# A mixing step that opens with the scores: attention scores, largest score and exponentials ahead of the weight products

## The chip, the cores and the metric

One core of one Trainium2 chip runs the whole program. The time is device time in microseconds from start to end of the program; lower is better. The engines are TensorE (PE), VectorE (DVE), ScalarE (ACT), GpSimd (POOL) and SyncE (SP), which issues most DMAs. Each runs its own list of instructions in order, and semaphores order the lists against each other.

## The reference, cut to what matters

Two layers over 2048 tokens of width 1024, in float32. Each layer mixes and then runs a mixture of experts. The change touches the mixing alone.

```
for l in range(DEPTH):
    h = rms_norm(x, norm_mix[l])
    proj = jnp.einsum('bsd,de->bse', h, w_in[l])
    q_a, k_a, v_a, u_b, q_c, k_c, v_c, g_c = jnp.split(proj, IN_SPLITS, axis=-1)
    y_a = sliding_window_sink_attention(q_a, k_a, v_a, q_norm[l], k_norm[l], sinks[l])
    y_b = multiscale_pool(u_b, pool_w[l], pool_scale[l])
    y_c = retention(q_c, k_c, v_c, g_c, pos)
    mix = jnp.concatenate([y_a, y_b, y_c], axis=-1)
    x = x + jnp.einsum('bse,ed->bsd', mix, w_out[l])
    x = x + moe_ffn(rms_norm(x, norm_ffn[l]), router_w, router_b, w_gate[l], w_up[l], w_down[l])
```

The attention has 8 query heads and 2 key heads of 64, normalises q and k, looks at the current and the last chunk of 64 tokens and adds a sink to each softmax. The retention part turns q and k by position (rotary rows) and carries a state from chunk to chunk.

## The kernel before

The mixing phase runs over 16 tiles of 128 tokens, as 18 steps, s = 0 to 17. Each step is a pipeline of three stages: the front takes tile s to q, k and the other columns in normalised form, the back does attention, retention, pooling and output projection of tile s - 1, and the tail routes tile s - 2 to experts. The steps are written out by hand for every engine, in the function `step` of each engine's block; nothing but that order and the semaphores decides what runs when.

**PE.** The products of the input weights for later tiles are cut into pieces and are filled in between the steps of the attention: `fill(0)` to `fill(7)`. In steps 2 to 13 (`FACTORED`) a fill is a `factor(j)`, four matmuls of 128x512 with one block of weights; seven of them give two tiles' columns (L1882). In step 1, and in 14 and 15, fills are halves of plain products (`whole`, L1853). Before, a step's order is: fills 0 and 1; the scores (L2042 attention, L2050 retention, L2054 state); fills 2, 3, 4; router products of the tail (L1958); the sums for the norm (`sumsq`, L1903); state and values of the retention (L2076, L2083); the turn of u (L1781); fill 5; the turn of the probabilities (L1781); fill 6; values (L2117); fill 7; and the output projection in two halves k = 0, 1 (L1947), with the rank matmuls (L1924, L1925) between them. The scores wait for `qkr_turned`, for free banks and for the last step's copies.

**DVE.** At a step's end `turn_of` (L1244, L1248) transposes the normalised x of tile s + 3, `add_x` (L1370) adds the two halves of the projection to x, `qkr_turn` (L1327 to L1332) transposes q, k and the rotated rows as they come back from a round trip through memory, and, in odd steps, `add_blocks` (L1356 to L1361) makes sums of blocks of x for the factored products, which `factor(2)` waits for. The next step begins with `qk_sums` (L1289 on: squares of q and k, inverse roots, and `h2n`, the normalised row for the experts, L1341), then a column addition (`finish_columns`, L1283), the largest score (L1425 to L1441), the turn of the router's x (`h2T_in`, L1380), the softmax (L1455 to L1463), and the scaled q and k (`qk_scaled`). After that it waits for PE's L2083 and does state, norm and routing. `choose`, in step 14, picks the expert that runs first.

**ACT.** A step begins with the square of the new x (L1048) and the tanh of the gate (L1003); then it copies product columns out of the banks (`partial_columns` L945 in factored steps, `whole_columns` L938 in the others), computes the exponentials (L1015, L1017) and `sumsq_front(s + 3)` (L928), the squares of the x pieces of tile s + 3, which SyncE has loaded. Later it sends q, k and rotated rows to memory (L962) and fetches them back turned in pieces (L968).

**SP.** In a factored step SP waits for each `prod_done` and then loads the block of weights that goes into the freed one of four slots (`load_block`, L560, 1 MB). Behind the first of these it stores the last tile's `h2n` (L593), loads the rotary rows (L597) and the tile's x (L478). At the step's end come the x pieces (L490), the store of the new x (L566) and its reload in pieces for the router (L572).

**POOL.** It multiplies the gate (L740) and rotates q and k (L751 to L763) once DVE's norm (`z_ready`) is there, does the pooling, and stores the table of slots (L812).

## Time and profile before

| | before |
|---|---|
| median of 3 runs | 3066.25 us (3060.61 to 3069.91) |
| the profiled execution | 3064.36 us |
| its span, first to last instruction | 3062.1 us |
| PE busy | 3005.1 us, 98% |
| DVE busy | 1440.2 us, 47% |
| POOL busy | 1096.4 us, 36% |
| ACT busy | 569.7 us, 19% |
| mixing phases | about 0 to 790 and 1545 to 2310 us |

PE is busy nearly all the time, so a reader looks for the places where it is not, and for what ended the wait there. In a list in order of time each row gives the start, the time taken, engine, line and operation; a bracket at the end is idle time of that engine just before, with what ended it. A matmul of float32 is recorded twice, so x16 is eight matmuls.

### The profile page before, as it was taken

What the parts mean: (1) busy time and instruction counts of PE and PEld (TensorE: products, weight loads), DVE (VectorE), ACT (ScalarE), POOL (GpSimd) and SP (SyncE); (2) the same over time, 40 slices, a digit from 0 to 9 for tenths busy, and PEclk for the clock granted to TensorE, in tenths of its full rate; (3) what the DMA queues carried; (4) which work ended last, traced back from release to release, by engine and by line L of the source; (5) the groups of instructions that cost most, each with busy time, mean ns of one, the idle gap of its engine ahead of it and who ended that gap; (6) DMA issues with size and microseconds to landing.
All of it is one profiled execution on the core that took longest, in us unless ns stands there. A gap on an engine that the chain in (4) does not pass through costs nothing.

```text
span 3062.1 us, 53087 instructions
## 1 busy us (share of the span) xinstructions
PE 3005.1 (98%) x17860; PEld 2130.7 (70%) x17860; DVE 1440.2 (47%) x4206; ACT 569.7 (19%) x1810; POOL 1096.4 (36%) x1370
## 2 busy tenths in 40 slices
PE   8999999999999999999999999999999999999998
PEld 4455545555799999888744455545558999998887
DVE  5577777767322222211155777777673222221211
ACT  2222222322111111101122222222221111111101
POOL 2133233223255555423222332233233555553322
PEclk9999999999999999999999999999999999999999
DMA  8767777764698999999976677767646989999996
GB/s 332 267 238 269 267 240 256 267 232 163 224 305 300 315 327 328 345 353 345 332 260 211 236 261 274 255 232 277 226 165 240 299 297 325 327 320 351 352 350 222
DMA packets 270050, 856.28 MB, mean 280 GB/s; under 512 B 70704, under 2 KB 138288, under 8 KB 210864
## 3 DMA queue, kind: packets, MB, share of 16 engines
q1 hardware_dynamic: 201344, 733.80, 64.5%
q0 software_dynamic: 46112, 77.70, 10.9%
q10 hardware_dynamic: 22320, 41.33, 4.4%
q8 instruction: 147, 2.41, 0.3%
q14 instruction: 127, 1.04, 0.1%
HBM read 738.61 MB, written 115.22 MB: 279 GB/s over the span
## 4 chain that ended last, share of the span: by engine, by line
PE 84%; DVE 7%; DMA 3%; DVEq 2%; issue 2%; ACT 1%; another core or an unknown queue 1%; SPq 1%; ACTq 0%; POOL 0%; POOLq 0%
PE bank L2188 31%; PE bank L1882 17%; PE bank L1947 13%; PE bank L2228 9%; PE bank L2218 7%; PE bank L1781 1%; PE bank L1853 1%; DVE arena L1273 1%; PE bank L2117 1%; PE bank L2083 1%; DMA wt<-arena 1%; PE bank L2042 1%; ACT arena L1015 1%; DMA out<-arena 1%
## 5 line engine op out<-in xcount | busy, mean ns | idle before, releaser
L2188 PEld LDWEIGHTS bank<-arena,wts 128*128 128x128 f32 x8192 | 987.8, 191 | 26.9 <-issue 24.1
L2188 PE MATMUL bank<-arena,wts 128*128 128x128 f32 (+7 forms) x8192 | 999.2, 283 | 6.1 <-issue 5.2
L1882 PE MATMUL bank<-wts 128*128 128x512 f32 x1056 | 471.6, 598 | 1.1 <-DVE wts L1283 0.4
L1947 PE MATMUL bank<-wts,arena 128*128 128x512 f32 x1024 | 453.7, 595 | 1.1 <-ACT arena L1096 1.1
L1756 DVE TENSOR_TENSOR arena<-arena,bank 128x128 f32<-128x128 f32 (+6 forms) x64 | 19.2, 300 | 926.1 <-ACT arena L1165 888.6
L1882 PEld LDWEIGHTS bank<-wts 128*128 128x128 f32 x1056 | 194.9, 190 | 229.8 <-issue 218.6
L850 POOL DMA_INDIRECT arena<-hrows,arena x288 | 290.1, 1007 | 167.4 <-issue 159.7
L1947 PEld LDWEIGHTS bank<-wts,arena 128*128 128x128 f32 x1024 | 189.4, 190 | 215.5 <-issue 213.7
L740 POOL TENSOR_TENSOR arena<-arena 128x256 f32<-128x256 f32 x32 | 25.0, 781 | 843.8 <-DVEq L1491 843.8
L876 POOL DMA_INDIRECT out<-arena x176 | 275.3, 1564 | 54.8 <-issue 54.8
L2228 PE MATMUL bank<-arena,wts 128*128 128x135 f32 (+6 forms) x2176 | 280.1, 289 | 0.0
L2228 PEld LDWEIGHTS bank<-arena,wts 128*128 128x128 f32 x2176 | 276.7, 190 | 0.0
L1853 PE MATMUL bank<-wts,arena 128*128 128x512 f32 x512 | 232.0, 607 | 2.9 <-DMA wts<-in_w_in 1.8
L2218 PE MATMUL bank<-wts,arena 128*128 128x512 f32 x480 | 212.8, 596 | 3.3 <-DVE arena L1756 3.3
L830 POOL TENSOR_TENSOR arena<-tab,quarter 128x5 int32<-128x5 int32 (+2 forms) x62 | 21.0, 338 | 491.2 <-DMA out<-arena 446.7
L1853 PEld LDWEIGHTS bank<-wts,arena 128*128 128x128 f32 x512 | 97.6, 195 | 117.6 <-issue 114.8
L2218 PEld LDWEIGHTS bank<-wts,arena 128*128 128x128 f32 x480 | 89.5, 191 | 105.8 <-issue 105.8
L1165 ACT ACTIVATE arena<-bank 128x256 f32<-128x256 f32 (+6 forms) x64 | 25.7, 402 | 712.1 <-PE bank L2188 669.5
L1153 ACT ACTIVATE arena<-arena,tab 128x256 f32<-128x256 f32 x176 | 73.9, 495 | 324.2 <-DVEq L1745 277.1
L1717 DVE STREAM_TRANSPOSE arena<-arena 128x256 f32<-128x256 f32 x276 | 122.7, 444 | 16.9 <-issue 0.2
L1882 PE MATMUL bank<-wts,arena 128*128 128x512 f32 x288 | 127.5, 592 | 0.0
L1744 DVE STREAM_TRANSPOSE arena<-bank 128x480 f32<-128x480 f32 (+3 forms) x102 | 57.5, 615 | 117.0 <-PE bank L2228 101.8
(281 smaller groups left out, 3064.8 us busy)
## 6 DMA issues: line engine op xcount, KB each, us to landing
wts<-in_w_gate SPq DMA_DIRECT2D x128, 1024.0 KB
wts<-in_w_up SPq DMA_DIRECT2D x128, 1024.0 KB
wts<-in_w_down SPq DMA_DIRECT2D x128, 1024.0 KB
wts<-wt SPq DMA_DIRECT2D x96, 1024.0 KB, 5.9
wts<-in_w_in SPq DMA_DIRECT2D x88, 1024.0 KB, 7.6
qkr_rows<-arena ACTq DMA_DIRECT2D x30, 640.0 KB, 3.3
arena<-qkr_rows ACTq DMA_DIRECT2D x120, 160.0 KB
hrows<-arena SPq DMA_DIRECT2D x36, 512.0 KB, 3.4
```

The lines of the kernel that those rows point to most:

```text
L850: e.indirect_dma_start(xg[b][:, g * PIECE:(g + 1) * PIECE], None, hpieces, bass.IndirectOffsetOnAxis(ap=piece[:, i, g:g + 1].bitcast(U32), ...
L876: e.indirect_dma_start(opieces, bass.IndirectOffsetOnAxis(ap=piece[:, i, g:g + 1].bitcast(U32), axis=0), ysb[b][:, g * PIECE:(g + 1) * PIE ...
L1015: a(pr[:, k, g], (bC, bD)[k][:, g * P:(g + 1) * P], ACT.Exp, bias=stat[:, 16 + n:17 + n], scale=1.0, accum_out=stat[:, 24 + n:25 + n])
L1153: a(y, y, ACT.Copy, scale=tab[:, i, g, 1:2].bitcast(F32)).then_inc(y_scaled, 1)
L1717: v.transpose(windows(xT_all[b], g * step, DC, 32 * GMAX, 32), x_piece)
L1744: v.transpose(y[:, 3 * k:3 * k + m], windows(bk, 0, m, w, w))
L1853: i = mm(bIP[n % 2][:, :], hT[:, d], weights, start=(d == 0), stop=(d == DC - 1))
L1882: i = mm(bIP[j in (1, 3, 6)][:, :], own[:, d], ring[k % SLOTS][:, d], start=(d == 0 and j in (0, 1, 3)), stop=(d == 3), skip_group_check=True)
L1947: i = mm(bIP[k][:, :], dT[o][:, d - 4] if d in (4, 5) else mixT[:, d], wout[:, d, 512 * k:512 * k + 512], start=(n == 0), stop=(n == DC - 1))
L2188: return mm(gu_at(f, k, w), lhs, xT[:, d, 0:w], start=start, stop=(d == DC - 1), skip_group_check=True)
L2218: j = mm((bF, bIP0)[k][:, :], hTm[:, f, 0:w], columns[:, 2 * k:2 * k + 2], start=(f == 0), stop=(f == FC - 1))
L2228: j = mm(dst, lhs, hTm[:, f, 0:w], start=(f == 0 and d % 3 == 0), stop=(f == FC - 1), skip_group_check=True)
```

## The change

On PE, steps 1 to 15 begin with the scores, and fills 0 and 1 come behind them. On DVE, `qkr_turn` stands ahead of both `add_x`; the step then begins with the largest score, then (steps 14 and 15) `norm_2`, then (even steps) `add_blocks` of the step before, the column addition, the softmax and `h2T_in`; `qk_sums` comes behind these. On ACT the exponentials and `sumsq_front` come right behind the first `partial_columns`, with a drain between them; the second `partial_columns`, and in step 1 the copy of columns (2, 0), stand behind them. On SP, in factored steps, the store of h2n, the rotary rows and x come behind the load that follows product 3; in the other steps they stay.

```diff
 (SP)
+                    def rows_through():
...
+                            e.dma_start(hrows[rows(s - 2), :], h2n if s <= TILES else hq).then_inc(h_stored, 16)
...
+                            e.dma_start(rt[b].rearrange("p n h d -> p (n h d)"), rot_d[rows(s), :]).then_inc(rt_full[b], 16)
...
+                                load_x(xr[b], xr_full[b], s)
                     if s in FACTORED:
                         wait_alone(e, prod_done, prod_of(l, s, 0))
                         load_block((s - 2) * 7 + SLOTS)
...
+                    else:
+                        rows_through()
...
                             load_block((s - 2) * 7 + j + SLOTS)
+                            if j == 3:
+                                rows_through()
 (ACT)
-                    if s in FACTORED:
-                        partial_columns(s, 0)
-                        partial_columns(s, 1)
-                    if s == 1:
-                        whole_columns(2, 0)
-                    if back:
+                    def exponentials():
...
+                    if s in FACTORED:
+                        partial_columns(s, 0)
+                    if back:
+                        exponentials()
+                        e.drain()
                         if s + 3 < TILES:
                             sumsq_front(s + 3)
+                    if s in FACTORED:
+                        partial_columns(s, 1)
+                    if s == 1:
+                        whole_columns(2, 0)
                     if s == 1:
                         whole_columns(2, 1)
 (DVE)
-                    if front and back:
-                        qk_sums(s)
-                    if s in FACTORED:
-                        finish_columns(s, 0)
-                    if back:
+                    def largest():
...
+                    if back and s < TILES:
+                        largest()
+                        if s >= LATE:
+                            norm_2(s - 1)
+                        if s % 2 == 0 and s < 13:
+                            add_blocks(s - 1)
+                        if s in FACTORED:
+                            finish_columns(s, 0)
+                        softmax()
+                        if tail:
+                            h2T_in()
+                    if front and back:
+                        qk_sums(s)
...
                     if back and s < TILES - 1:
+                        if s < TILES - 1:
+                            qkr_turn(s)
                         add_x(s, o, 0)
                         if s == TILES - 2:
                             choose()
                         add_x(s, o, 1)
-                        qkr_turn(s)
-                        if s % 2 and s < 12:
-                            add_blocks(s)
-                        if s + 1 >= LATE:
-                            norm_2(s)
 (PE)
+                    if back and s < TILES:
+                        scores()
                     if s == 0:
                         whole(0, 0)
...
                     fill(0)
                     fill(1)
                     if s == TILES:
                         project(t0 - 1, b, 1, (0, 4))
+                    if s == TILES:
+                        scores()
```

What stands in a row on PE at the opening of step 1, before (bank and arena are PSUM and SBUF; L1903 is the last `sumsq` of step 0, x8 is two fills):

```order
L1903 MATMUL bank<-arena,cst 32x4 x4
L1853 MATMUL bank<-wts,arena 128x512 x8
L2042 MATMUL bank<-arena 128x128 x8
L2050 MATMUL bank<-arena 128x128 x4
L2054 MATMUL bank<-arena 128x64 x4
L1853 MATMUL bank<-wts,arena 128x512 x12
L1903 MATMUL bank<-arena,cst 32x4 x4
```

and after:

```order
L1922 MATMUL bank<-arena,cst 32x4 x4
L2042 MATMUL bank<-arena 128x128 x8
L2050 MATMUL bank<-arena 128x128 x4
L2054 MATMUL bank<-arena 128x64 x4
L1872 MATMUL bank<-wts,arena 128x512 x20
L1922 MATMUL bank<-arena,cst 32x4 x4
```

The two fills (8 matmuls) have moved behind the scores; the other steps move in the same way.

ACT in the same step, before (L1003 the tanh, L938 the copy of columns (2, 0) and later (2, 1), L1015 and L1017 the exponentials, L928 the squares for tile 4):

```order
L1003 ACTIVATE arena<-arena 128x256
L938 ACTIVATE arena<-bank 128x512
L1015 ACTIVATE arena,stat<-bank,stat 128x128 x8
L1017 ACTIVATE stat<-stat 128x8
L928 ACTIVATE arena<-arena 128x256 x4
L938 ACTIVATE arena<-bank 128x512
```

and after:

```order
L1010 ACTIVATE arena<-arena 128x256
L1017 ACTIVATE arena,stat<-bank,stat 128x128 x8
L1019 ACTIVATE stat<-stat 128x8
L935 ACTIVATE arena<-arena 128x256 x4
L945 ACTIVATE arena<-bank 128x512 x2
```

The copy of columns (2, 0) has moved behind the squares.

DVE from the end of an odd step into an even one, before (L1248 the turn of x, L1370 the two additions, L1327 to L1332 the turning of q, k and the rotated rows, L1356 to L1361 the block sums, L1289 the squares of q and k):

```order
L1248 STREAM_TRANSPOSE wts<-arena 128x4x4x32 x2
L1370 TENSOR_TENSOR arena<-arena,bank 128x512 x2
L1327 STREAM_TRANSPOSE arena<-arena 128x2x2x32 x2
L1329 STREAM_TRANSPOSE arena<-arena 128x2x4x32 x2
L1331 TENSOR_SCALAR arena<-arena,qgs 128x4x64
L1332 STREAM_TRANSPOSE arena<-arena 128x4x4x32
L1356 TENSOR_TENSOR wts<-wts 128x512
L1357 TENSOR_TENSOR wts<-wts 128x512
L1359 TENSOR_TENSOR wts<-wts 128x512
L1361 TENSOR_TENSOR wts<-wts 128x512
L1289 TENSOR_TENSOR arena<-arena 128x640
```

and after (L1433 to L1449 is the largest score, L1367 the first block sum):

```order
L1259 STREAM_TRANSPOSE wts<-arena 128x4x4x32 x2
L1338 STREAM_TRANSPOSE arena<-arena 128x2x2x32 x2
L1340 STREAM_TRANSPOSE arena<-arena 128x2x4x32 x2
L1342 TENSOR_SCALAR arena<-arena,qgs 128x4x64
L1343 STREAM_TRANSPOSE arena<-arena 128x4x4x32
L1381 TENSOR_TENSOR arena<-arena,bank 128x512 x2
L1433 TENSOR_TENSOR arena<-bank,cst 128x2x128 x2
L1443 TENSOR_REDUCE stat<-bank 128x4 x2
L1446 TENSOR_TENSOR stat<-stat,par 128x8
L1448 TENSOR_SCALAR stat<-stat 128x8
L1449 TENSOR_TENSOR stat<-par,stat 128x8
L1367 TENSOR_TENSOR wts<-wts 128x512
```

The turning has moved ahead of the additions, and the largest score ahead of the block sums and of the squares.

## Rows read from the trace of the kernel before

**Rows 1.** Stages: window, length, busy PE, PEld, DVE, ACT, POOL; clock; DMA
```profile
150.00:660.00 510.00, 509.46 (x2177) 256.93 (x2177) 383.09 (x1210) 129.78 (x464) 155.37 (x277) 1.00 0.73 257
```

**Rows 2.** Order of time, PE, opening of step 6: start, us, line, operation
```profile
308.78 7.03 PE L1882 MATMUL bank<-wts,arena 128*128 128x512 f32 x16
315.74 1.16 PE L2042 MATMUL bank<-arena 64*128 64x128 f32 x16
...
317.67 10.69 PE L1882 MATMUL bank<-wts 128*128 128x512 f32 x24
```

**Rows 3.** Order of time, DVE, end of step 5 to opening of step 7
```profile
305.12 0.67 DVE L1248 STREAM_TRANSPOSE arena<-arena 128x512 f32<-128x512 f32 x1
...
308.98 0.69 DVE L1370 TENSOR_TENSOR arena<-arena,bank 128x512 f32<-128x512 f32 x1 [2.32 <-PE bank L1947]
...
310.81 0.35 DVE L1331 TENSOR_SCALAR arena<-arena,qgs 128x256 f32<-128x256 f32 x1
...
311.91 0.69 DVE L1356 TENSOR_TENSOR wts<-wts,arena 128x512 f32<-128x512 f32 x1
...
321.09 0.75 DVE L1425 TENSOR_TENSOR arena<-bank,cst 128x256 f32<-128x256 f32 x2
...
323.92 1.25 DVE L1380 STREAM_TRANSPOSE wts<-wts 128x1024 f32<-128x1024 f32 x1
...
330.42 0.29 DVE L1470 TENSOR_TENSOR arena<-bank,arena 128x128 f32<-128x128 f32 x1 [0.70 <-PE bank L2083]
...
350.24 1.23 DVE L1244 STREAM_TRANSPOSE wts<-arena 128x1024 f32<-128x1024 f32 x1
...
354.19 0.69 DVE L1370 TENSOR_TENSOR arena<-arena,bank 128x512 f32<-128x512 f32 x1 [1.85 <-PE bank L1947]
```

**Rows 4.** DMA queue of ACT, packets, MB and share, 351 to 352 us
```profile
q10 hardware_dynamic: 5, 0.00, 1.3%
```

**Rows 5.** Rotary rows, L597, 250 to 700 us: issue to landing
```profile
DMA to landing us min/median/max: 3.2/4.3/6.2
```

**Rows 6.** Order of time, POOL, step 6: the rotation begins
```profile
336.87 0.72 POOL L751 TENSOR_TENSOR arena<-arena 128x256 f32<-128x256 f32 x1
```

**Rows 7.** Order of time, step 1 of the first layer: PE, DVE, ACT
```profile
73.14 7.13 PE L1853 MATMUL bank<-wts,arena 128*128 128x512 f32 x16
...
75.45 0.70 DVE L1332 STREAM_TRANSPOSE arena<-arena 128x512 f32<-128x512 f32 x1
...
91.79 0.37 ACT L1015 ACTIVATE arena<-bank,stat 128x128 f32<-128x128 f32 x1 [10.87 <-DVEq L1442]
...
95.89 0.42 ACT L928 ACTIVATE arena<-arena 128x256 bf16<-128x256 f32 x1 [1.10 <-DMA arena<-in_x]
...
97.65 0.29 PE L1903 MATMUL bank<-arena,cst 128*32 128x4 f32 x8 [4.94 <-ACT arena L928]
```

**Rows 8.** Order of time, step 1 of the second layer: PE, DVE
```profile
1600.24 7.13 PE L1853 MATMUL bank<-wts,arena 128*128 128x512 f32 x16
...
1601.30 0.52 DVE L1331 TENSOR_SCALAR arena<-arena,qgs 128x256 f32<-128x256 f32 x1
...
1609.02 1.25 DVE L1244 STREAM_TRANSPOSE arena<-arena 128x1024 f32<-128x1024 f32 x1
...
1623.21 0.25 PE L1903 MATMUL bank<-arena,cst 128*32 128x4 f32 x8 [3.40 <-ACT arena L928]
```

**Rows 9.** Stages, just behind that wait; columns as in rows 1
```profile
1624.60:1628.00 3.40, 3.40 (x9) 1.85 (x9) 2.23 (x12) 0.89 (x4) 0.00 (x0) 0.50 0.96 405
```

**Rows 10.** Order of time, step 14 of the first layer: PE, DVE
```profile
686.60 1.09 PE L1781 MATMUL bank<-cst,arena 128*128 128x128 f32 x8 [0.69 <-DVE arena L1463]
...
703.92 0.49 DVE L1637 TENSOR_TENSOR arena<-cst,base 128x32 f32<-128x32 f32 x1
...
707.09 0.69 DVE L1370 TENSOR_TENSOR arena<-arena,bank 128x512 f32<-128x512 f32 x1
```

**Rows 11.** DMA queue of ACT, packets, MB and share, 706 to 707 us
```profile
q10 hardware_dynamic: 10, 0.01, 3.9%
```

More of the change, by code:

```diff
@@ L585, in step @@
                         store_x(TILES - 1, 1 - b)
+                    def rows_through():
+                        if tail:
+                            wait_alone(e, h2n_ready, t0 - 1)
+                            if s == TILES:
+                                wait_alone(e, rows0_in, h0 + 16)
+                            e.dma_start(hrows[rows(s - 2), :], h2n if s <= TILES else hq).then_inc(h_stored, 16)
+                        if front:
+                            if tail:
+                                wait_alone(e, rope_ready, t0 - 1)
+                            e.dma_start(rt[b].rearrange("p n h d -> p (n h d)"), rot_d[rows(s), :]).then_inc(rt_full[b], 16)
+                            if s == 0:
+                                load_rest()
+                                wait_alone(e, hT_ready, t0 + 2)
+                                load_pieces(2)
+                                for i in range(4):
+                                    store_made(i)
+                                wait_alone(e, hT_ready, t0 + 3)
+                                load_pieces(3)
+                                for i in range(4, 8):
+                                    store_made(i)
+                                clear()
+                            if tail:
+                                wait_alone(e, x_stored, (t0 - 1) * 16)
+                                load_x(xr[b], xr_full[b], s)
                     if s in FACTORED:
@@ L1442, in step, with softmax @@
                         e.drain().then_inc(neg_max, 1)
-                    if tail and s != TILES:
-                        if back:
-                            h2T_in()
-                        else:
-                            norm_2(TILES)
-                            e.wait_ge(pe_numbers, l + 1)
-                            spot(0)
-                    if s == TILES:
-                        add_x(TILES - 1, b, 1)
-                    if back:
+                    def softmax():
                         e.wait_ge(tanh_gate, t0)
@@ L1464, in step @@
                                         bc(stat[:, 24:32].unsqueeze(2), [P, 8, P]), ALU.mult).then_inc(probs_ready, 1)
+                    if back and s < TILES:
[7 more added lines that the diff above has]
+                        softmax()
+                        if tail:
+                            h2T_in()
+                    if front and back:
+                        qk_sums(s)
+                    if s == TILES:
+                        largest()
+                    if tail and not back:
+                        norm_2(TILES)
+                        e.wait_ge(pe_numbers, l + 1)
+                        spot(0)
+                    if s == TILES:
+                        add_x(TILES - 1, b, 1)
+                    if s == TILES:
+                        softmax()
                     if front and back and s < LATE:
@@ L2055, in step @@
                         i.then_inc(pe_scores, 1)
+                    if back and s < TILES:
+                        scores()
+                    if s == 0:
+                        whole(0, 0)
+                        whole(0, 1)
+                        sumsq(1)
+                        whole(0, 2)
+                        whole(0, 3)
+                        whole(1, 0)
+                        sumsq(2)
+                        whole(1, 1)
+                        fold(0)
+                        fold(1)
+                        whole(1, 2)
+                        u_turn()
+                        whole(1, 3)
+                        sumsq(3)
+                    fill(0)
+                    fill(1)
+                    if s == TILES:
+                        project(t0 - 1, b, 1, (0, 4))
+                    if s == TILES:
+                        scores()
                     if s == TILES:
```

44 lines of the change are left out of this document (1 added, 43 removed).

## The prediction

> **What bounds the kernel now.** I read the table by stages first. The middle of the first layer's mixing phase, 150 to 660 us, has PE busy for 509.46 of 510.00 us at full clock [rows 1]; the second layer repeats it. The reader is to see that PE has nothing to win there: whatever the other engines do sooner, PE waits for none of them. What can move the time is (1) a new wait at a place where PE has none, 12 times a layer, and (2) the edges of the phase, where PE does wait: its first back step (step 1) and its last ones (14 to 16).
>
> Then PE's order of time [rows 2]. O is the moment when the second half of a step's projection ends and the next opens (308.78 for step 6; the pattern repeats every 45.2 us). Before, two weight products stand there (308.78 to 315.74, 7.0 us), then the scores (315.74 to 317.67, 1.9 us). A product is thus 3.5 us. Those two products were the cover for all that VectorE does between two steps. The change takes the cover away.
>
> **The change, part by part.** The sum is made against the profiled execution's own 3064.4 us, which is 1.9 below the median of the three runs, 3066.25.
>
> (a) Scores at O, queries and keys turned before the additions. No instruction is added or dropped; they change place. The scores need the turned queries and keys. Turning them and handing over takes 2.33 us: from the start of the second addition at 308.98 to the next work at 311.91 it is 2.93 [rows 3], and the addition takes 0.6 of it. Before, VectorE began this after the second addition, at O + 0.8, and was done 3.8 us before the scores. Now it begins when the last transpose of the normalised x is done. The tightest opening of the layer is step 7's: VectorE is free at 350.24 + 1.23 = 351.47 [rows 3]; with 0.2 for the wait instruction and 2.33 it is done at 354.0. The second addition started at 354.19 [rows 3], 0.2 after PE has moved on (308.98 against 308.78 in the step before [rows 2, 3]), so O is 354.0 there. Room: none. At step 6's opening it is 305.12 + 0.67 + 0.2 + 2.33 = 308.3 against 308.8 [rows 3]: 0.5. I put the room of all 24 at 0 to 0.7, 0.4 on average. The returned rows must have landed as well: in the same step five last packets of ScalarE's queue are left after 351.0 [rows 4], 0.3 us before VectorE is free. So the wait is 0 to 0.3 us a time. 24 openings: 0 to 7 us; I take 0.5, since most have room.
>
> Both additions now come behind the turning: the first at about O - 0.1, the second at O + 0.2 as before. The products that need the banks start at O + 1.9 and O + 5.4. Hidden.
>
> (b) Largest score, exponentials. Largest score takes 2.83 (321.09 to 323.92 [rows 3]), from O + 2.0 to O + 4.9. On even steps the four block sums follow, 4 x 0.7 and their hand-over (0.69 each [rows 3]): done at O + 7.8; PE's third product now starts at O + 1.9 + 7.0 = O + 8.9. 1.1 to spare. VectorE then waits for PE's second product (O + 8.9) for its column addition, which PE wants at O + 12.4. ScalarE copies the first product at O + 5.4 to 6.1, runs the exponentials for 3.0 and the squares for 1.6, and is at its next copy at O + 10.8, before PE's third product is out (O + 12.4). The rest of VectorE's list (softmax, h2T, squares of q and k) is the same work as before; it had 0.7 us of idle left when PE released it at O + 21.6 (330.42 [rows 3]) and had lost the wait for the exponentials as well. I get it there at O + 20, since the 2.3 of turning now lie ahead of O and 1.2 of waiting for the scores come in. From that point on the step is unchanged. Nothing gained, nothing lost: 0.
>
> (c) SyncE's rows behind the fourth block. The rotary rows are issued once h2n is written; only the scaling of q and k (1.1 us) stands between that and the O + 20 of (b), so this is at about O + 19, against O + 12 before. They land in 4.3 us (median; 6.2 at most in this stretch) [rows 5], at O + 23.5 to O + 25.5. GpSimd's rotation starts at 336.87 = O + 28.1 [rows 6]. 2.6 to 4.6 us of cover: 0. If that cover were gone, the rotation, the store and the return behind it would all slip, and (a) has no room for it. The block loads of products 5 to 7 go out earlier than before, the eighth as before.
>
> (d) Step 1, first layer. Here the scores can't be early. PE is through at 73.2 (start of the next piece 73.14 [rows 7]), the turning ends at 75.45 + 0.70 and a hand-over, 76.3. PE waits 3.1 us. Scores to 78.2, four products to 92.2. The fifth writes a bank that ScalarE's copy of column block (2, 0) must have emptied, and that copy now stands behind the exponentials and behind the squares for step 4. The squares wait for a load: they start at 95.89 after a wait for it [rows 7], whatever the exponentials do (8 and the small one, 91.79 to 94.79, 3.0 us). 95.89 + 1.6 + 0.6 = 98.1. PE idles 92.2 to 98.1, does the fifth product until 101.6 and only then the piece that it began at 97.65 after 4.94 us of idling [rows 7]. Term: +4.0. Bounds: if the load lands 4 us sooner (nothing behind it changed), -4; if the wait at 73 also costs clock, +6.
>
> (e) Step 1, second layer. The turning ends at 1601.30 + 0.44 + 0.70 = 1602.5 [rows 8]; PE was through at 1600.24 [rows 8] and waits 2.2. Scores to 1604.5, four products to 1618.5. VectorE turns the fourth tile's x from 1609.02 for 1.25 [rows 8]; largest score with its two memsets 3.2, exponentials 3.0, squares 1.6 (loaded in time here), copy 0.6: 1618.7. Fifth product to 1622.2, then the piece that began at 1623.21 after 3.40 us [rows 8]: 0.9 sooner. That idle time was followed by 3.4 us at granted clock 0.50 [rows 9], 1.2 of 2.4 GHz, 1.7 us lost. With the idle time split in 2.2 and 0.2 this loss may go or may come at the first half. Between -2.6 and +1; I take -2.2.
>
> (f) Steps 14 and 15. Before, PE waited 0.69 for the softmax in step 14 [rows 10] and as much in step 15; this goes (-0.3 each, as ScalarE's u copy is next). But step 14's rows return late: ten packets are left after 706.0 [rows 11] while PE moves on at 706.9, 0.2 ahead of the second addition [rows 10]. About 1 us of the return is won by the earlier softmax, so landed at 705.4, turned at 707.7: PE waits 1.1. Behind the turning come the first addition (0.7), the choice of the first expert (703.92 to 707.09, 3.2 us [rows 10]) and only then the second addition, 4.4 us later than at 707.09. x is stored and reloaded for the router that much later, and PE's router products, now at 720.2, wait until 721.8. Against the waits that go: +1.2 a layer, between -1.1 (the return early enough) and +3 (all of it behind each other). Two layers: +2.4.
>
> Sum: 0.5 + 0 + 0 + 4.0 - 2.2 + 2.4 = +4.7 us, 3069.1 on the profiled execution's scale and 3070.9 on the median's. I say 3070.
>
> **A rule weighed.** In (a) the scaling of the keys (L1331, a tensor_scalar from SBUF to SBUF) moves from a time when GpSimd is idle to one when GpSimd issues its table stores. It took 0.35 us alone [rows 3], and 0.52 us at 1601.30, when GpSimd was copying [rows 8]. The Trainium skill, SBUF — State Buffer, section Who interferes with whom, says that VectorE and GpSimd share one pair of ports, that a tensor_scalar can take it for the whole instruction, and that the one that comes second "fully blocks". By that rule the 0.17 us at 1601.30 is a wait for the pair, and each scaling could now wait for the end of a GpSimd instruction that holds it: with half a microsecond at each of 24 openings, less the room, the sum would be 3 to 6 us higher, 3073 to 3075. No row shows the scaling beside a table store, so the sum goes by the 0.35.
>
> **The rivals.** First, slower: the turning is late at every opening. Place: VectorE between its last transpose and the scores. It decides where the chain grows by more than the room. The key scaling, held up by 0.17 us as at 1601.30 [rows 8], would not do; a chain 0.9 us longer than now would (0.4 of room, 0.5 beyond it), and so would packets that land as much later. 0.5 us at 24 openings is 12 us, in place of the 0.5 in the sum: 3064.4 + 4.2 + 12 = 3081. For it: the margin of 0.0 in the tightest step and packets that land 0.3 before they are needed. Against it: most openings have some room, and a PE that waits moves everything else with it, so the lateness doesn't add up. 0.20.
>
> Second, no effect: (d), (e) and (f) cancel, the low clock of (e) goes, the returns of (f) come in time: -4 to +1, 3060 to 3065. For it: PE's 509.46 of 510.00. 0.20.
>
> Third, faster: all idle time of step 1 (4.94 and 3.40) and its low clock goes, and (f) wins 1.1 a layer: -4.9 - 3.4 - 1.7 - 2.2 = -12, 3052. Against it: in the first layer the load sets the end. 0.05.
>
> The forecast itself, +1 to +9: 0.55.
>
> **How the numbers follow.** About 0.3%, 9 us, is what a measurement of this kernel can tell from no change. Within it lie the forecast and the second rival, 0.75, of which I give 0.02 to the slower side: same 0.73, slower 0.22, faster 0.05. The range goes from 3060 (second rival) to 3084, the sum of the upper ends, 3064.4 + 7 + 6 + 1 + 6; outside lie the third rival and odd cases.
>
> **What would show it.** PE before the scores in steps 2 to 13: no idle time, or tenths. A wait of about 3 and 2 us before the first scores of each layer. In the first layer's step 1, PE idle for about 6 us before its fifth product, released by ScalarE's copy, and the squares still released by their load at about 96. About 1 us before the scores of step 15, and VectorE's second addition some 4 us later there. The step's length, 45.1 us, unchanged. If openings show 0.5 us or more each, the first rival holds; if PE's idle time before the fifth product is missing, (d) is wrong; if the steps get shorter, my reading of PE as full is wrong.

## The result and the profile after

| | before | after |
|---|---|---|
| median | 3066.25 us | 3080.9 us (3078.28 to 3085.75, 8 runs) |
| ratio to the kernel before | | 1.0051, 95% interval 1.0040 to 1.0062 |
| the profiled execution | 3064.36 us | 3087.86 us |
| its span | 3062.1 us | 3085.9 us |

The change makes the kernel 14.65 us slower, half a per cent, more than a measurement leaves open. I had said 3070 and put a chance of 0.73 on "within 0.3%". The time lies inside my range, in the case that I called the first rival. The profiled execution of after is 7.0 us above its median, that of before 1.9 below, so the two traces lie 23.8 us apart in span and show some 9 us more than the medians do. The places are the same in other executions, as the experiments show; the size at each place varies.

The page of after, its head and PE's line (busy us and share, then the weight load, VectorE, ScalarE and GpSimd):

```profile
span 3085.9 us, 53121 instructions
PE 3008.8 (98%) x17860; PEld 2136.8 (69%) x17860; DVE 1440.2 (47%) x4206; ACT 572.9 (19%) x1810; POOL 1081.9 (35%) x1370
```

PE is busy for about as long as before (3005.1 us), so the time has gone into waiting. The waits of PE in after (the line of the waiting instruction, what ended the wait; us in total, times, longest):

```profile
PE bank L2042 <- DVEq L1344: 26.0, 14, 5.6
...
PE bank L1872 <- ACT arena L945: 3.3, 1, 3.3
...
PE bank L1922 <- ACT arena L935: 1.9, 1, 1.9
```

L2042 is the first matmul of the scores, L1344 the hand-over behind VectorE's turning of queries and keys. Before, PE never waited there. What has become smaller is the last row, the wait for the squares. In the kernel before it was:

```profile
PE bank L1903 <- ACT arena L928: 12.3, 3, 4.9
```

The stages of the mixing phases' middle, after (columns as in rows 1):

```profile
150.00:660.00 510.00, 503.65 (x2182) 255.33 (x2181) 376.93 (x1188) 129.41 (x461) 148.74 (x264) 1.00 0.75 253
1690.00:2185.00 495.00, 489.39 (x2077) 247.30 (x2076) 366.74 (x1145) 125.58 (x447) 148.39 (x264) 1.00 0.74 251
```

Where there was 0.5 us of idle time [rows 1] there are now 6.4, and 5.6 in the second layer. To see what each stretch costs, I took the end of each step's last projection matmul (L1947, now L1966) from PE's list and subtracted:

| stretch, us | before | after | difference |
|---|---|---|---|
| start to the end of step 1, layer 1 | 127.9 | 132.6 | +4.7 |
| steps 2 to 13, layer 1 | 543.2 | 548.0 | +4.8 |
| step 14 | 35.9 | 35.9 | 0.0 |
| steps 15 and 16 | 63.5 | 66.0 | +2.4 |
| on to the end of step 1, layer 2 | 882.6 | 883.9 | +1.4 |
| steps 2 to 13, layer 2 | 542.5 | 548.7 | +6.2 |
| step 14 | 35.9 | 36.7 | +0.8 |
| steps 15 and 16 | 63.1 | 64.0 | +0.9 |
| the rest | 767.5 | 770.1 | +2.6 |

11 of the 23.8 us are in the 24 steps whose openings I had put at 0.5 together, the others at the edges of the two phases and between them. The +2.6 of the rest, where the code is the same, I have not followed. The waits at these 24 openings come to 12.1 us. Behind one of them, 2.2 us long at 1939 us, TensorE's clock was at the lower of its two levels for a while, which makes about 1.7 us more (half of 3.4):

```profile
1942.90:1946.30 3.40, 3.40 (x15) 1.97 (x12) 2.17 (x5) 1.35 (x3) 0.00 (x0) 0.50 0.38 154
```

The waits before the scores of steps 6 and 8 in the first layer, 2.6 and 2.0 us, were not followed by such a stretch. Against 12.1 + 1.7 the steps took only 11.0 us longer, so the new order gained 2.8 elsewhere in them (see (b) below).

**One late opening, followed back.** Step 6 of the first layer, the one that the prediction worked with. PE, after, in order of time (start, us, as in rows 2):

```profile
306.72 7.11 PE L1966 MATMUL bank<-wts,arena 128*128 128x512 f32 x16
316.47 1.16 PE L2042 MATMUL bank<-arena 64*128 64x128 f32 x16 [2.64 <-DVEq L1344]
```

The projection ends at 313.83 and PE stands for 2.64 us. VectorE at the same place:

```profile
310.04 0.67 DVE L1259 STREAM_TRANSPOSE arena<-arena 128x512 f32<-128x512 f32 x1
314.08 0.51 DVE L1338 STREAM_TRANSPOSE arena<-arena 128x128 f32<-128x128 f32 x2 [3.38 <-DMA arena<-qkr_rows]
...
315.59 0.70 DVE L1343 STREAM_TRANSPOSE arena<-arena 128x512 f32<-128x512 f32 x1
```

VectorE was free at 310.7 and idle for 3.38 us: its list isn't late, the returned rows are. ScalarE's queue, which carries them out (L969) and back (L975):

```profile
302.11 0.34 ACTq L969 DMA_DIRECT2D qkr_rows<-arena  x1
308.94 1.76 ACTq L975 DMA_DIRECT2D arena<-qkr_rows  x4
```

and the same queue in the step behind it, whose opening has no wait:

```profile
350.22 0.34 ACTq L969 DMA_DIRECT2D qkr_rows<-arena  x1
353.25 1.76 ACTq L975 DMA_DIRECT2D arena<-qkr_rows  x4
```

The store is issued 33.4 and 33.8 us behind the scores. In one its landing lets the fetch go after 3.0 us, in the other after 6.8. The DMA queues in the two stretches behind the first store, 304.6 to 306.1 us (packets, MB, share of 16 engines):

```profile
DMA packets 13, 0.04 MB, mean 27 GB/s; under 512 B 8, under 2 KB 8, under 8 KB 8
...
q1 hardware_dynamic: 5, 0.04, 6.4%
```

and 306.2 to 308.4 us:

```profile
q10 hardware_dynamic: 8, 0.04, 5.0%
q14 instruction: 1, 0.01, 0.9%
```

This is the cause of the 2.64 us. 6.4% is one sixteenth: a single DMA engine is still working off packets of SyncE's queue (q1, 8 KB in 0.31 us each) while the others are idle, and only then does it send its eight packets of the store (q10) and one of instructions. The store's semaphore lets the fetch go only when the last engine is through. Eight packets of 8 KB on each of 16 engines are 1 MB, one block of weights: what the store meets is the last block ahead of it. SyncE's list shows what had been put ahead of it, after:

```profile
287.60 0.33 SPq L592 DMA_DIRECT2D hrows<-arena  x1
288.05 0.35 SPq L596 DMA_DIRECT2D arena<-in_rot  x1
288.85 0.44 SPq L478 DMA_DIRECT2D arena<-in_x  x1
289.40 0.42 SPq L560 DMA_DIRECT2D wts<-in_w_in  x1
294.04 4.63 SPq L560 DMA_DIRECT2D wts<-wt  x2
```

The rows (512 + 256 + 512 KB) go out 19 us behind the scores, 14 us ahead of the store, with three blocks of 1 MB behind them. Before, the same three went out 2 to 7 us behind the scores, 20 to 25 ahead of the store. Counted packet by packet over all factored steps, the last one of SyncE's queue that the store meets ended 0.3 to 2.2 us behind the store's issue before, and 0.5 to 4.1 in after. Where that is over 1 us, the store's last packet ends 1.6 us, eight packets, behind it (2.2 here, with the one of instructions between); where it is less, the last packet ends 2.6 us behind the issue. From issue to landing of the store, 150 to 680 us, before (L962) and then after (L969):

```profile
DMA to landing us min/median/max: 2.9/3.2/4.0
```

```profile
DMA to landing us min/median/max: 2.9/4.2/6.7
```

### The profile page after: what moved, and what is told of

It reads as the page before. It is cut to its first block, busy times and chain, and to the rows that moved or that the text cites. A ratio compares the mean times of both kernels' runs of the same rounds, so it can differ in the third digit from the quotient of the medians.

```text
span 3085.9 us, 53121 instructions
## 1 busy us (share of the span) xinstructions
PE 3008.8 (98%) x17860; PEld 2136.8 (69%) x17860; DVE 1440.2 (47%) x4206; ACT 572.9 (19%) x1810; POOL 1081.9 (35%) x1370
## 3 DMA queue, kind: packets, MB, share of 16 engines
q0 software_dynamic: 46112, 77.70, 10.8%
## 4 chain that ended last, share of the span: by engine, by line
PE 79%; DMA 6%; DVE 6%; issue 2%; DVEq 2%; POOLq 1%; POOL 1%; ACT 1%; another core or an unknown queue 1%; ACTq 1%; SPq 1%
PE bank L2211 31%; PE bank L1901 17%; PE bank L2251 9%; PE bank L1966 7%; PE bank L2241 6%; PE bank L1872 3%; DMA qkr_rows<-arena 2%; DMA arena<-qkr_rows 2%; PE bank L2042 1%; PE bank L2106 1%; PE bank L1800 1%; DVE arena L1284 1%; POOLq L771 1%; DMA wt<-arena 1%
## 5 line engine op out<-in xcount | busy, mean ns | idle before, releaser
L1966 PE MATMUL bank<-wts,arena 128*128 128x512 f32 x1024 | 453.7, 595 | 1.1 <-ACT arena L1107 1.1
L1966 PEld LDWEIGHTS bank<-wts,arena 128*128 128x128 f32 x1024 | 189.4, 190 | 215.5 <-issue 213.7
L1059 ACT ACTIVATE arena<-arena 128x1024 bf16<-128x1024 f32 x32 | 33.8, 1057 | 444.8 <-DVE arena L1381 444.6
```

The lines of the kernel that those rows point to most:

```text
L1059: a(squares, xr[o], ACT.Square, accum_out=stat[:, at:at + 1]).then_inc(sumsq_2, 1)
L1966: i = mm(bIP[k][:, :], dT[o][:, d - 4] if d in (4, 5) else mixT[:, d], wout[:, d, 512 * k:512 * k + 512], start=(n == 0), stop=(n == DC - 1))
```

## The experiments

Each ran five rounds beside the kernel before on the same chip; ratios are to that. The first eight ran where the kernel before takes 3087 us, the last three where it takes 3069. Theory A: 1.25 MB of rows ahead of the q/k store make it late, and with it the openings. Theory B: VectorE's list is too long once the cover is gone.

**The changed kernel again.**

> The changed kernel itself, as the base for the kernels beside it. Its ratio to the kernel before should be 1.005 again (1.004 to 1.0065), and the profile should again show waits of 10 to 14 us in all before the scores in steps 3 to 14, about 3 us before step 15's, and 10 to 11 us in the two steps 1.

1.0041 (1.0028 to 1.0054). PE's waits before the scores are 23.8 us in all, 15 times, 5.5 at most. This is the base for the others; steps 2 to 13 take 545.0 and 547.5 us.

**Rows behind the store.**

```diff
...
                     if s in FACTORED:
                         wait_alone(e, prod_done, prod_of(l, s, 0))
                         load_block((s - 2) * 7 + SLOTS)
+                        rows_through()
...
-                            if j == 3:
-                                rows_through()
+                        wait_alone(e, qkr_stored, (l * (TILES - 1) + s + 1) * 16)
+                        normed_through()
+                        x_through()
```

`rows_through` now loads the rotary rows alone, `normed_through` stores h2n, `x_through` loads x.

> The changed kernel, but in factored steps the rotary rows are loaded behind the first block (as before the change), and the store of h2n and the load of x wait until the q/k store has landed. Theory A (the openings are late because 1.3 MB of rows now stand in the DMA engines ahead of the q/k store, so that the slowest engine finishes it late): the q/k store lands in about 3.2 us again instead of 4.2 (median, with 6.7 at most), PE's waits for the turned queries and keys in steps 3 to 14 fall from 12.7 us in all to under 3, and the kernel takes 6 to 10 us less than the changed one. Theory B (the openings are late because VectorE's list is too long once the cover is gone; the landing is a by-product): the waits in steps 3 to 14 stay at 10 us or more and the time stays within 3 us of the changed kernel. A third outcome, x landing too late for the additions or the return itself slowed by the rows beside it, would show as landings of the return of over 6 us.

1.0369 (1.0348 to 1.0390), the third outcome. The store is punctual, 150 to 680 us:

```profile
DMA to landing us min/median/max: 2.9/3.1/3.9
```

but PE now waits before the scores at 29 of the 30 openings, 3.3 us in the mean:

```profile
PE bank L2049 <- DVEq L1351: 95.5, 29, 5.0
```

The h2n store and x now go out together with the fetch (at 323.44 and 323.87 us in one step, the fetch at 323.4), and its last packet comes 7 to 10 us behind its issue in steps 2 to 13, in place of 4.1 to 4.5. So other traffic delays the round trip in either half, and 1 MB beside the fetch costs more than 1.25 MB well ahead of the store.

**The SyncE part alone on the kernel before.**

```diff
 (before)
...
                             load_block((s - 2) * 7 + j + SLOTS)
+                            if j == 3:
+                                rows_through()
```

(As in the change, `rows_through` holds the three transfers, and the other steps issue them where they stood.)

> The kernel before, with the SyncE part of the change alone: the store of h2n, the rotary rows and x behind the load that follows product 3. Both theories: the time stays within 4 us of the kernel before, because the turning had 3.8 us of cover there. Theory A also expects the q/k store to land later than its 3.3 us median in some steps (over 4.5 us at most), though less than in the changed kernel, since h2n is ready early here and the rows go out about 3 us sooner. Theory B expects the landing unchanged at 3.2 to 3.3 us.

1.0002 (0.9993 to 1.0010). The store's landing goes from at most 4.0 to at most 5.5 us (median 3.3), and nothing is lost: the turning there has its 3.8 us of cover. So some lateness comes with SyncE's order alone, and its cost comes with PE's. The median moves less than in after (4.2): here h2n goes out 17 us ahead of the store, in after 14.5, since it is written later there.

**One product of cover.**

```diff
+                    if s > 0:
+                        fill(0)
                     if back and s < TILES:
                         scores()
...
-                    fill(0)
+                    if s == 0:
+                        fill(0)
                     fill(1)
```

> The changed kernel, but on PE one weight product (fill 0, 3.5 us) stands ahead of the scores in steps 1 to 15, the other behind them. If the loss is the lost cover at the openings (both theories A and B say so, against the rival that it comes from the phases' edges or from VectorE's and ScalarE's new order): all waits of up to 2.7 us before the scores in steps 2 to 15 vanish (12.7 + 3.5 us in the profile), the waits of 5.6 and 5.0 us in the two steps 1 fall by about 3.5 each, and the time falls by 12 to 20 us against the changed kernel, to the kernel before or up to 5 us below it. If the edges or the new order cost it, at most 7 us come back.

1.0298 (1.0285 to 1.0312), against my expectation of a gain. The waits at the openings are gone as expected (3.4 us are left of 23.8), but others are worth far more:

```profile
PE bank L1901 <- DVEq L1373: 26.9, 12, 2.5
...
PE bank L1901 <- issue: 17.3, 19, 2.5
PE bank L1872 <- ACT arena L945: 12.5, 2, 9.2
PE bank L1977 <- DVEq L1395: 8.9, 4, 2.2
```

L1373 is the hand-over behind the block sums, once in each of the 12 even steps; L945 is the copy in step 1, L1395 the turn of the router's x. All of these now stand behind the largest score on VectorE, or behind the exponentials on ScalarE, so they are 3.5 us later with the scores, while PE comes to the third product (fill 2) at the same time as before. What the row "issue" waits for the trace doesn't show; some of these waits stand at the opening, before the product that is now first. Idle time is not all: in steps 2 to 13 PE is idle for 21.9 and 22.8 us (3.6 and 6.0 in the changed kernel as run again), and the same matmuls keep it busy for 550.5 and 555.7 us in place of 541.5 and 541.5, at a mean granted clock of 0.99 and 0.98. That is 35 us of waits and 23 us of matmuls that took longer, a part of it by the clock. The new order on VectorE and ScalarE only works with the scores at the very opening.

**ScalarE's copy first, in step 1.**

```diff
                         partial_columns(s, 0)
+                    if s == 1:
+                        whole_columns(2, 0)
                     if back:
                         exponentials()
...
-                    if s == 1:
-                        whole_columns(2, 0)
```

> The changed kernel, but in step 1 ScalarE copies column block (2, 0) ahead of the exponentials, as before the change. My term (d) says that this copy's place costs PE 3.3 us of waiting at its fifth product in the first layer, and nothing in the second; but PE then goes on to the sums of squares, which wait for the same load. So PE's wait for the copy vanishes and a wait for the squares of about the same end comes in its place, one product (3.5 us) later: 2 to 4 us less than the changed kernel if the load decides, no difference if something behind it in step 1 does.

1.0024 (1.0014 to 1.0034), 0.17% under the changed kernel as run again, 0.27% under its first measurement. In the first layer step 1 ends at 127.5 us, 5.1 before the changed kernel's 132.5: more than the row of the wait (3.3) says, since PE's clock was also low behind that wait (mean granted clock 0.68 from 99.0 to 104.4 us in after). The wait for the squares that I expected in its place didn't come: PE reached them without idle time.

```profile
99.28 0.25 PE L1922 MATMUL bank<-arena,cst 128*32 128x4 f32 x8
```

The 2.2 us of this wait that the execution has are between the layers, at 1566 us.

**h2n behind the return.**

```diff
...
                             if j == 3:
-                                rows_through()
+                                x_through()
+                        wait_alone(e, qkr_in, (l * (TILES - 1) + s + 1) * 64)
+                        normed_through()
```

The rotary rows go behind the first block, as in the run above.

> The changed kernel, but in factored steps the rotary rows are loaded behind the first block again, x stays behind the fourth block's load, and the store of h2n (512 KB) waits until the fetch of the turned q/k rows has landed, so that it is beside neither the store nor the fetch. Theory A (rows in the DMA engines ahead of the q/k store make the openings late): 0.75 of the 1.25 MB are gone from that window, the q/k store lands in 3.3 to 3.6 us (median), PE's waits before the scores of steps 3 to 14 fall to 2 to 7 us from 10 to 14, and the time falls by 5 to 9 us against the changed kernel. Theory B (VectorE's list decides): the waits and the time stay, within 3 us.

1.0014 (1.0006 to 1.0023). Store, 150 to 680 us:

```profile
DMA to landing us min/median/max: 2.9/3.3/6.0
```

Of the 26 openings of steps 2 to 14, 21 have no wait at all and only two over 0.4 us (1.5 and 1.4). Steps 2 to 13 take 541.7 and 542.8 us, 3.4 and 4.7 less than in the changed kernel beside it. The waits before the scores are

```profile
PE bank L2051 <- DVEq L1353: 17.6, 8, 5.8
```

of which 10.8 in the two steps 1 and 3.4 in the two steps 15. Theory A holds, B falls: VectorE's list is the same here, and it is in time.

**Two block loads behind the return as well.**

```diff
                         for j in range(1, 7):
+                            if j == 5:
+                                wait_alone(e, qkr_in, (l * (TILES - 1) + s + 1) * 64)
```

> As the kernel with h2n behind the return, and in addition the loads behind products 5 and 6 (1 MB each, issued 8 and 4 us ahead of the q/k store) wait for the return as well. Theory A: the store and the fetch now have the DMA engines to themselves, the store lands in about 2.9 us in every step, and no wait of more than 0.3 us is left before the scores in steps 3 to 14; the time is 9 to 13 us under the changed kernel. A rival: the 2.5 MB that now start at the opening make the store of the new x and its reload late, or the blocks come late for products 2 and 3 of the next step (needed 12 us and more behind the return), which would show as waits of PE for weights or of VectorE for the reload. Theory B: nothing changes.

> The kernel with both (loads 5 and 6 and h2n behind the return) and ScalarE's copy of column block (2, 0) ahead of the exponentials in step 1. The two places are independent, so the gains add: copy first was worth 0.27% (8 us) against the changed kernel, the DMA part 9 to 13 by theory A. Together 0.994 to 0.999 of the kernel before; by theory B 1.002.

1.0210 (1.0190 to 1.0230), and with the copy first 1.0209 (1.0192 to 1.0225). The first half is as theory A has it; the store with the DMA engines to itself, 150 to 680 us:

```profile
DMA to landing us min/median/max: 2.9/3.0/3.4
```

and no opening of steps 2 to 13 late by over 0.3 us in either kernel. But the rival named beside it takes all and more:

```profile
PE bank L1911 <- DMA wts<-wt: 40.4, 22, 3.6
...
PE bank L2052 <- DVEq L1354: 8.0, 4, 3.1
```

The last two block loads go out 18 and 14 us later than in after (in step 5, 43.5 and 44.0 us behind the scores in place of 25.4 and 29.7), and the ring of four weight blocks can't give up 2 MB for so long. Here too the waits are not all: the matmuls of steps 2 to 13 take 17 us more than in the changed kernel as run again (550.3 and 550.0 against 541.5 twice). Keeping the engines quiet for a round trip is right only for traffic that nobody waits for, as h2n.

**The two edits together, and work put into step 1's wait.**

> The changed kernel with the two edits that each took about 0.27% off it: the store of h2n behind the return of the q/k rows (rotary rows behind the first block), and ScalarE's copy of column block (2, 0) ahead of the exponentials in step 1. If the lateness of the q/k store at the openings and the copy's place are separate losses, the gains add: 1.0041 - 0.0027 - 0.0027 = 0.9987 of the kernel before (0.997 to 1.0005). If they share a wait, it stays near 1.0014.

0.9997 (0.9988 to 1.0005), 3066.55 us against 3068.91. I expected 0.9987, with a range of 0.997 to 1.0005: inside the range, and 0.1% above the value. The gains add within their intervals: against the changed kernel's 1.0041 it is 0.44%, and from each alone 0.17 + 0.27. Steps 2 to 13 take 541.3 and 541.2 us, 12 times 45.1, and 1.9 and 1.4 less than in the trace of before. What stands against that gain is left in steps 14 to 16: 101.4 and 102.3 us in place of 99.4 and 99.0.

```diff
+                    if s == 1:
+                        for u in range(1):
+                            fill(u)
                     if back and s < TILES:
                         scores()
```

(`range(2)` in the second of the two; the fills are left out behind the scores there.)

> As the kernel with both edits, and in step 1 alone PE does one half product (3.5 us) ahead of the scores, inside the 5.6 and 5.0 us that it waits there for the turned queries and keys. The scores start no later, and 3.5 us of work lie in idle time: if PE's list decides the rest of step 1, the time falls by 3.5 us a layer, 7 in all (0.9965 of before); if the next opening already hangs on step 1's own round trip of the q/k rows (its rows were turned only 0.15 us ahead of the scores with the copy first), nothing or under 3 us comes back.

> The same with two half products (7 us) ahead of the scores in step 1, as in the kernel before. The scores come 1.4 and 2.0 us later than they could, but all of PE's wait is filled: 5.6 and 5.0 us of idle time gone, so up to 10 us under the kernel with both edits (0.9955 of before) if PE's list decides; if the exponentials and the copy behind them decide, it is at the time of the kernel with one half product or above it.

0.9995 (0.9987 to 1.0004) and 0.9994 (0.9985 to 1.0003): no difference that can be measured. In the first layer, step 1 ends at 128.0 and 128.5 us in place of 127.5. The wait before the scores is filled, and the one for the squares grows (in the first layer's step 1 it is 1.8, 5.3 and 6.1 us in the three kernels): there the load ahead of the squares sets the end of step 1, as my argument against the third rival said. In the second layer the stretch that ends with step 1 gets 5 to 6 us shorter (882.1, 877.0, 875.6), and 2.8 of that go again in waits before two later openings, 1.1 at step 2's and 1.7 behind a store that landed after 6.0 us.

## Why the prediction was wrong in its sum, though the time lies in its range

**The step that failed is (c), and (a) with it.** (c) put the move of SyncE's rows at 0 by asking one question: do the rotary rows still arrive before GpSimd wants them? They do; GpSimd's rotation began 27.5 us behind the scores in most steps (28.1 behind the opening was what I worked with), and the rotary rows, issued 19.3 us behind them, had landed 6.7 us later at the latest. I did not ask what the 1.25 MB do to the transfers behind them. I named the consequence, "(a) has no room for it", and the point of decision, packets that land 0.5 us beyond the room. The store landed 1.0 us later in the median and 2.7 at the worst. The sum has 0.5 us for 24 openings; the trace has 11 us in steps 2 to 13 (7 in the execution run again, 545.0 + 547.5 against 543.2 + 542.5). With h2n behind the return this falls to -1.3.

**The first rival was right in place and sign, not in mechanism, and its number is luck.** I had the turning late at every opening by 0.5 us, 12 us in all and 3081. The waits do sum to 12.1 us and the median is 3080.9. But the turning was late at ten of the 24 by 0.3 to 2.6 us, because of the returned rows and not because VectorE's chain grew. My argument against it was partly right: a late opening gives the next round trip more time, so late ones don't pile up. In after, 13 of the 24 wait for 0.05 us or less. And the other terms that I added to the 12 us came out otherwise, (e) with the wrong sign.

**(a), VectorE's margin.** I had put the room at 0 to 0.7 us. That fits roughly: at the openings without a wait the turning mostly ended 44.1 to 45.0 us behind the start of the last scores, against the step's 45.09. The term that was too small is the way from the returned rows to the turned ones. Where PE waited, it took 2.7 to 3.5 us from the last packet of the return to the end of the turning, and I had 2.3; with rows that land when [rows 4] says, that alone uses up the room.

**(b), the reordered lists.** Right at 0, and a little better: the kernel before took 45.2 to 45.6 us in its even steps, and the new order takes 45.09 where no row is late, 1.4 to 2.1 us a layer. What PE waited for there no row shows. That this order hangs on the scores being first, I had not seen; the run with one product of cover did.

**(d), step 1 of the first layer.** Mechanism right: PE idle behind the fourth product, released by ScalarE's copy, and the squares released by their load. After, PE and then ScalarE:

```profile
77.44 2.08 PE L2042 MATMUL bank<-arena 64*128 64x128 f32 x16 [5.57 <-DVEq L1344]
...
81.04 14.76 PE L1872 MATMUL bank<-wts,arena 128*128 128x512 f32 x32
99.06 5.40 PE L1872 MATMUL bank<-wts,arena 128*128 128x512 f32 x8 [3.25 <-ACT arena L945]
```

```profile
96.82 0.42 ACT L935 ACTIVATE arena<-arena 128x256 bf16<-128x256 f32 x1 [6.04 <-DMA arena<-in_x]
```

+4.7 to the end of the step against +4.0. My lower bound, -4, doesn't follow from my own numbers: a load that lands 4 us sooner gives 98.1 - 4 + 3.5 = 97.6 us, which is 0 against the kernel before. The parts were off: 5.6 us before the scores where I had 3.1 (PE was through 1.3 us sooner and the turning 1.1 later), 3.3 before the fifth product where I had 5.9. The first of these waits differs between kernels with the same opening: it is 3.1 us in the one with both edits, as I had it, and 5.7 in the one with the copy alone, and step 1 of both ends at 127.5 us. And the waits cost clock. Behind these waits the scores took 2.08 us in place of 1.16 [rows 2]; the stages 77.4 to 81.1 and 1616.0 to 1619.7 us, after:

```profile
77.40:81.10 3.70, 3.67 (x33) 3.58 (x33) 2.85 (x12) 0.42 (x1) 2.66 (x6) 0.50 1.01 402
...
1616.00:1619.70 3.70, 3.61 (x32) 3.52 (x33) 2.89 (x11) 1.59 (x2) 2.58 (x6) 0.50 0.66 222
```

Granted clock 0.50, the lower of the two levels, after 5.6 and 5.0 us of idling: 3.6 us for the scores in place of 1.9, 1.7 lost each time. My upper bound had this.

**(e), step 1 of the second layer.** Wrong in sign: I took -2.2. The wait for the squares is gone, as predicted, but PE waited 4.96 us for the turning in place of 2.2. From the end of step 0's sums (L1903, now L1922) to the end of step 1 it is 55.3 us against 52.8, +2.5. The turning stood where I read it, but VectorE had been kept by the making of a weight block, which waits for a store to land; after:

```profile
1610.86 2.29 DVE L1284 TENSOR_TENSOR arena<-wts,arena 128x2048 f32<-128x2048 f32 x1 [5.25 <-DMA wt<-arena]
```

This came 2.8 us later against PE's list than before. Counted from the wait for the squares before it (1565.3, before 1552.8), VectorE's work on the blocks began 1.1 us later, and PE's list was 1.6 us sooner, mostly since the 48 records of products behind that wait took 20.87 us in place of 22.49. I had treated the time of the turning as fixed to PE's list, and it isn't. Where the wait came out near my 2.2, so did the term: it is 2.3 us in the kernel with the copy first and 1.7 in the first kernel with two block loads behind the return, and the same stretch takes 49.8 and 50.3 us there, 3.0 and 2.5 less than before.

**(f), steps 14 and 15.** Right in kind: the rows returned late before step 15. PE, then VectorE's second addition, after:

```profile
719.07 1.16 PE L2042 MATMUL bank<-arena 64*128 64x128 f32 x16 [2.58 <-DVEq L1344]
...
731.72 0.64 PE L1977 MATMUL bank<-wts,par 128*32 128x128 f32 x16
```

```profile
721.88 0.69 DVE L1381 TENSOR_TENSOR arena<-arena,bank 128x512 f32<-128x512 f32 x1
```

2.6 and 0.9 us for 1.1. The second addition is 5.4 us behind the projection's end (4.6 by my count) and costs nothing: the router's products follow PE's list without a gap. Steps 14 to 16 came to +2.4 and +1.7 against my +1.2. No experiment took this part away.

**The rule weighed.** The key scaling did not decide anything. In after, 14 of the 28 turnings ahead of steps 2 to 15 lie beside a table store of GpSimd. The scaling takes 0.35 us in eight of them, as alone, and 0.44 to 0.58 in six; four of these are ahead of steps 2 to 13, and none of the four openings waited. The Trainium skill (SBUF — State Buffer, Who interferes with whom) is borne out by 0.2 us at six places, and in the other eight the store didn't hold the scaling up at all.

**The second rival** (no effect) failed with (c); what it said of (d), (e) and (f) cancelling was not so either. With the DMA order mended and the copy back no effect is what the chip gives: the order of the change is worth nothing over the kernel before, within about 0.1%. PE at 509.46 of 510.00 us [rows 1] said so.

## What to carry to other kernels

When a transfer is moved, ask for two deadlines: its own, and that of every transfer that will now stand behind it in the DMA engines. Here a store of 512 KB that nobody waits for belonged behind the latency-bound round trip: with the rotary rows and x, 14 us ahead of it, it made ten openings of 24 late, and with x beside the fetch it made nearly all of them late. The weight blocks, which PE does wait for, could not be moved out of its way. And before cover is taken away from a wait, look at the worst landing rather than the median: under the cover a landing of 5.5 us cost nothing, and without it one of 6.7 us cost 2.6. Count a wait of some microseconds on TensorE for more than its length, since the matmuls behind it can be slower.

## What was not expected of the hardware

The store, which is spread over 16 engines, ended with the slowest of them, and they had drifted apart by several microseconds. At 304.6 us fifteen engines had finished blocks and store, and one had 3.8 us of packets left. Packet by packet, that engine was in a run of eight 8 KB packets of SyncE's queue, 302.7 to 306.2 us, of which the first took 1.38 us in place of 0.31; its eight packets of the store, issued at 302.1, came only behind the run. The Trainium skill (DMA: Bandwidth & Descriptors, section Queues, rings and completion order) says that each engine goes round its queues and empties a whole group of descriptors of one, typically 9 to 17, before it takes the next. The trace agrees for SyncE's run: eight packets and the small one that ends them, nine in all, without a break, while the store stood by. The store's own eight were not kept together like that, for a packet of instructions came in behind the second. Either way, a store of 0.2 us packets waited for a whole run of large ones. Even with h2n out of the way two stores of 26 landed late (last packets 5.1 and 5.7 us behind the issue), so part of the loss is chance, and why one engine falls behind is open. The same store took from 2.9 to 6.7 us with nothing changed in its own packets.
